# Expert tables moved from the expert block into routing, bias parts laid out for two-at-once rounding, in a decoder layer with 32 experts

**Profile.** The page is one execution under the profiler, slowest core; times in us unless marked ns, Lnnn a source line. Parts: engine busy times, 40 slices in busy tenths (PEclk is TensorE's granted clock), DMA queues, the critical chain, the costliest instruction groups (busy, mean ns, idle before and its releaser), DMA issues. The chain is left out here.

```text
span 1614.4 us, 26911 instructions
## 1 busy us (share of the span) xinstructions
PE 1451.6 (90%) x10237; PEld 954.5 (59%) x10237; DVE 988.9 (61%) x1308; ACT 671.1 (42%) x739; POOL 282.6 (18%) x242
## 2 busy tenths in 40 slices
PE   4999988989996399999999999999999999999990
PEld 4898853577754366566565564664665655646650
DVE  3589975765343867566565665675665656656744
ACT  4543354232213336346355354463463553544520
POOL 3002302314001012121121120220211211202200
PEclk9999998889997599999999999999999999999995
DMA  4222101000102589999999999999999999999976
GB/s 137 79 79 80 40 1 63 2 4 3 69 14 69 221 319 422 420 420 419 422 411 402 422 415 407 421 412 412 415 402 422 415 402 420 418 406 422 402 322 265
DMA packets 86195, 455.81 MB, mean 282 GB/s; under 512 B 13413, under 2 KB 27806, under 8 KB 36882
## 3 DMA queue, kind: packets, MB, share of 16 engines
q1 hardware_dynamic: 77808, 437.99, 67.2%
q0 software_dynamic: 7392, 16.79, 2.7%
q10 hardware_dynamic: 930, 0.10, 0.0%
HBM read 447.23 MB, written 16.78 MB: 287 GB/s over the span
## 5 line engine op out<-in xcount | busy, mean ns | idle before, releaser
L2276 DVE TENSOR_TENSOR weights_lo<-weights_raw,weights_hi 128x2048 fp32r<-128x2048 f32 x192 | 430.3, 2288 | 145.5 <-ACT weights_hi L2203 143.7
L2203 ACT ACTIVATE weights_hi<-weights_raw 128x2048 fp32r<-128x2048 f32 x192 | 357.8, 1905 | 44.8 <-DMA weights_raw<-in_exp_w_down 31.3
L2103 PE MATMUL bank<-weights_hi,gathered_parts 128*128 128x512 f32 x1024 | 256.8, 393 | 3.0 <-DVE gathered_parts L2283 3.0
L2123 PE MATMUL bank<-weights_raw,gathered_small 128*64 128x512 f32 x1024 | 230.3, 597 | 0.0
L2103 PEld LDWEIGHTS bank<-weights_hi,gathered_parts 128*128 128x128 f32 x1024 | 192.0, 189 | 52.3 <-issue 9.4
L2045 POOL TENSOR_TENSOR small<-small 128x1 f32<-128x1 f32 x48 | 57.2, 1192 | 821.8 <-DVE out_rows L2372 581.3
L2103 PE MATMUL bank<-weights_hi,activation_parts 128*128 128x512 f32 x512 | 138.3, 414 | 21.3 <-ACT weights_hi L2203 21.0
L2123 PEld LDWEIGHTS bank<-weights_raw,gathered_small 128*64 128x64 f32 x1024 | 69.3, 137 | 129.4 <-issue 125.5
L2103 PE MATMUL bank<-weights_lo,gathered_parts 128*128 128x512 f32 x512 | 137.3, 390 | 0.0
L2103 PEld LDWEIGHTS bank<-weights_hi,activation_parts 128*128 128x128 f32 x512 | 94.9, 195 | 54.7 <-ACT weights_hi L2203 30.6
L2123 PE MATMUL bank<-weights_raw,activation_small 128*64 128x512 f32 x512 | 120.4, 602 | 0.0
(11 more groups left out here) (458 smaller groups left out, 2075.6 us busy)
## 6 DMA issues: line engine op xcount, KB each, us to landing
weights_raw<-in_exp_w_gu SPq DMA_DIRECT2D x256, 1024.0 KB, 12.6
weights_raw<-in_exp_w_down SPq DMA_DIRECT2D x128, 1024.0 KB, 12.7
ring<-in_w_in SPq DMA_DIRECT2D x13, 1024.0 KB, 5.2
weights_raw<-y_rows SPq DMA_DIRECT2D x16, 512.0 KB, 9.7
w<-in_w_out SPq DMA_DIRECT2D x4, 1024.0 KB, 6.5
h<-in_x SPq DMA_DIRECT2D x4, 512.0 KB, 5.2
xn_rows<-xh SPq DMA_DIRECT2D x4, 512.0 KB, 2.6
out<-h SPq DMA_DIRECT2D x4, 512.0 KB, 6.1
```

The costliest lines, as they stand in the source:

```text
L2103: mm = MM(o[:, :], stationary, w[:, q, c0 + j * 512:c0 + (j + 1) * 512], start=first, stop=False)
L2123: mm = MM(o[SB * i:SB * (i + 1), :], stationary, w[:, 512 * i:512 * (i + 1)], start=first, stop=False)
L2203: C(w_hi[:, s % 4, :], raw8[:, j, :], ACT.Copy).then_inc(hi_ok, 1)
L2276: V.tensor_tensor(w_lo[:, s % 4, :], raw8[:, j, :], w_hi[:, s % 4, :].bitcast(F32), ALU.subtract).then_inc(lo_ok, 1)
```

**Old kernel.**

| | before |
|---|---|
| time, median of 3 runs | 1617.84 us (1617.71 to 1618.36) |
| the profiled execution | 1616.13 us, span 1614.4 us |
| PE busy | 1451.6 us (90%) |
| VectorE busy | 988.9 us (61%) |
| ScalarE busy | 671.1 us (42%) |
| DMA | 455.81 MB, mean 282 GB/s over the span |
| 510 to 524 us | PE busy 6.18, VectorE 5.97, ScalarE 5.28 us; PE clock 0.50; DMA share 0.38 |
| 538 to 553 us | PE busy 9.64, VectorE 10.62, ScalarE 8.28 us; PE clock 0.61; DMA share 0.55 |
| 553 to 565 us | PE busy 2.82, VectorE 10.73, ScalarE 6.35 us; PE clock 0.50; DMA share 0.14 |
| 565 to 580 us | PE busy 13.44, VectorE 13.44, ScalarE 10.07 us; PE clock 0.79; DMA share 0.89 |
| 640 to 700 us | PE busy 59.46, VectorE 37.06, ScalarE 28.20 us; PE clock 1.00; DMA share 1.01 |

**Computes.**

```python
def moe_ffn(xn, router_w, router_b, w_gu, b_gu, w_dn, b_dn):
    # 512 tokens, D = 1024, 32 experts, 4 per token, D_FF_EXPERT = 1024
    logits = (xt @ router_w + router_b).astype(jnp.float32)
    top_val, top_e = lax.top_k(logits, TOP_K_EXPERTS)
    gates = jax.nn.softmax(top_val, axis=-1)
    ...
    # tokens are grouped by expert into blocks of rows; blk_e is the expert of a block
    blk_e = jnp.clip(jnp.searchsorted(pend, jnp.arange(n_blk) * MOE_BLOCK, side="right"), 0, N_EXPERTS - 1)
    ...
    def expert_block(args):
        xblk, e = args
        hgu = xblk @ w_gu[e] + b_gu[e]
        glu = jnp.minimum(hgu[:, :D_FF_EXPERT], SWIGLU_LIMIT)
        lin = jnp.clip(hgu[:, D_FF_EXPERT:], -SWIGLU_LIMIT, SWIGLU_LIMIT)
        act = (lin + 1.0) * glu * jax.nn.sigmoid(SWIGLU_ALPHA * glu)
        return act @ w_dn[e] + b_dn[e]
```

**Patch.** In `route`, after the values of the tables are made and TensorE is released to build them, VectorE now makes the comparison tables, their sums, `eint` and `expert_is`. These instructions stood at the start of `experts`, are the same in form and number, and use the same memory. They stand ahead of the bias remainders. The bias parts change places: the highest part now lies in partitions 64 to 95, the middle one in 32 to 63, the lowest in 0 to 31. So each step works on partitions from 0 on: roundings of 96, 64 and 32 partitions in place of 96, 32, 32 and 32, subtractions of 64 and 32 in place of three of 32. The bias matmul adds all 96 partitions with the same selection, so the order of the parts does not matter to it.

```diff
--- before.py
+++ after.py
@@ -1753,6 +1753,10 @@
     vals = wide[:, 4096:4096 + 64 * NIT]
     m.ends, passed = w[:, 3840:3840 + 2 * NE], w[:, 3904:3904 + 2 * NE]
     ef0, first = w[:, 3968:3970], w[:, 3970:3971]
+    le_a = m.xt[:, 64:64 + NIT * 2 * NE].rearrange("p (b e) -> p b e", b=NIT)
+    le_b = m.xt[:, 2304:2304 + NIT * NE].rearrange("p (b e) -> p b e", b=NIT)
+    ef = m.xt[:, 3456:3456 + 2 * NIT]
+    past = m.xt[:, 3584:3584 + NIT]
     sem = m.sem
     rank_up, m_ok, v0_ok, g_ok = sem("ranks_up"), sem("choice_ready"), sem("top_ready"), sem("gates_up")
     m.bias_in, dch = sem("bias_loaded"), sem("route_dve_step")
@@ -1806,10 +1810,10 @@
                                          accum_out=gsum[:, t:t + 1])
                 a.then_inc(g_ok, 1)
             act.wait_ge(m.bias_in, 96)
-            for n, (lo, hi) in enumerate(((0, 96), (32, 64), (64, 96), (64, 96))):
+            for n, rows in enumerate((3 * NE, 2 * NE, NE)):
                 if n >= 1:
                     act.wait_ge(left, n)
-                nc.scalar.activation(m.bias[lo:hi, :], m.bias_raw[lo:hi, :], ACT.Copy).then_inc(cut, 1)
+                nc.scalar.activation(m.bias[0:rows, :], m.bias_raw[0:rows, :], ACT.Copy).then_inc(cut, 1)
 
         @block.vector
         def _(dve):
@@ -1890,10 +1894,22 @@
             V.tensor_tensor(val[:, :, 1, :].rearrange("p (n l) c -> p n l c", n=n),
                             at_col.rearrange("p (n l c) -> p n l c", n=n, l=2),
                             g.unsqueeze(2).unsqueeze(3).to_broadcast([P, n, 2, NIT]), ALU.mult).then_inc(vals_ok, 1)
-            for n, (lo, hi) in enumerate(((32, 64), (64, 96), (64, 96))):
-                dve.wait_ge(cut, (1, 1, 3)[n])
-                r = m.bias_raw[lo:hi, :]
-                V.tensor_tensor(r, r, m.bias[lo:hi, :], ALU.subtract).then_inc(left, 1)
+            be = [P, NIT, 2 * NE]
+            V.tensor_tensor(le_a, m.ends.unsqueeze(1).to_broadcast(be), m.iota[:, 0:NIT].unsqueeze(2).to_broadcast(be), ALU.is_le)
+            be = [P, NIT, NE]
+            link(V.tensor_tensor(le_b, m.b_end.unsqueeze(1).to_broadcast(be),
+                                 m.iota[:, 0:NIT].unsqueeze(2).to_broadcast(be), ALU.is_le))
+            V.tensor_reduce(ef[:, 0:NIT], le_a, AX.X, ALU.add)
+            link(V.tensor_reduce(ef[:, NIT:2 * NIT], le_b, AX.X, ALU.add))
+            link(V.tensor_scalar(past, ef[:, 0:NIT], float(NE), -float(NE), ALU.is_ge, ALU.mult))
+            link(V.tensor_tensor(ef[:, 0:NIT], ef[:, 0:NIT], past, ALU.add))
+            link(V.tensor_scalar(ef, ef, float(NE - 1), None, ALU.min))
+            link(V.tensor_copy(m.eint, ef))
+            link(V.tensor_scalar(m.expert_is, ef, m.pmod, None, ALU.is_equal))
+            for n, rows in enumerate((2 * NE, NE)):
+                dve.wait_ge(cut, n + 1)
+                r = m.bias_raw[0:rows, :]
+                V.tensor_tensor(r, r, m.bias[0:rows, :], ALU.subtract).then_inc(left, 1)
             dve.wait_ge(tab_up, 1)
             got = bank[2][:, 0:4 * NIT].rearrange("p (l v c) -> p l v c", l=2, v=2)
             V.tensor_copy(m.tab[:, 2:4, :], got[:, :, 1, :])
@@ -1941,10 +1957,6 @@
     y_dram = m.y_rows.rearrange("(k t p) d -> p t k d", k=TOPE, t=NT)
     parts = m.raw[:, :].rearrange("p (t k d) -> p t k d", t=NT, k=TOPE)
     wide = m.ring
-    le_a = m.xt[:, 64:64 + NIT * 2 * NE].rearrange("p (b e) -> p b e", b=NIT)
-    le_b = m.xt[:, 2304:2304 + NIT * NE].rearrange("p (b e) -> p b e", b=NIT)
-    ef = m.xt[:, 3456:3456 + 2 * NIT]
-    over = m.xt[:, 3584:3584 + NIT]
     sem = m.sem
     hi_ok, lo_ok, a_used, b_used = (sem(n) for n in (
         "weights_hi_ready", "weights_lo_ready", "split_weights_used", "plain_weights_used"))
@@ -2285,18 +2297,6 @@
 
             V.tensor_copy(ids, m.idx[:, :, 0]).then_inc(idx_ok, 1)
 
-            be = [P, NIT, 2 * NE]
-            V.tensor_tensor(le_a, m.ends.unsqueeze(1).to_broadcast(be), m.iota[:, 0:NIT].unsqueeze(2).to_broadcast(be), ALU.is_le)
-            be = [P, NIT, NE]
-            link(V.tensor_tensor(le_b, m.b_end.unsqueeze(1).to_broadcast(be),
-                                 m.iota[:, 0:NIT].unsqueeze(2).to_broadcast(be), ALU.is_le))
-            V.tensor_reduce(ef[:, 0:NIT], le_a, AX.X, ALU.add)
-            link(V.tensor_reduce(ef[:, NIT:2 * NIT], le_b, AX.X, ALU.add))
-            link(V.tensor_scalar(over, ef[:, 0:NIT], float(NE), -float(NE), ALU.is_ge, ALU.mult))
-            link(V.tensor_tensor(ef[:, 0:NIT], ef[:, 0:NIT], over, ALU.add))
-            link(V.tensor_scalar(ef, ef, float(NE - 1), None, ALU.min))
-            link(V.tensor_copy(m.eint, ef))
-            link(V.tensor_scalar(m.expert_is, ef, m.pmod, None, ALU.is_equal))
             dve.sem_inc(ids_ok, 1)
             dve.wait_ge(ready, 1)
             low_part(0, 0)
```

**Predicted.** It took the kernel as bound by the VectorE, ScalarE and gather chain before the expert loop, then by the loop's weight loads on DMA. +5.0 - 2.1 = +2.9 us gave 1620.6 us, range 1618.9 to 1622.2.

**Effect.** New time over old: 1.0024, so close to no change.

The changed kernel took 1620.2 us (median of 14 runs, 1618.55 to 1626.94), the kernel before 1617.43 us (14 runs, 1614.82 to 1619.23). The ratio is 1.0024, with a 95% interval of 1.0013 to 1.0034: slower by 0.24%, about 3.9 us (2.1 to 5.5). This ratio is not that of the two medians, which lie 2.8 us apart (1.0017); the later series are compared by the same kind of ratio. The profiled execution of the changed kernel took 1625.91 us, with a span of 1624.1 us, and is thus one of its longest; its span is 9.7 us above that of before, and a part of that lies where nothing was changed (last row of the table further down).

A forecast was written before the change was run, and what follows sets the result against it.

The forecast's parts named there:

- +5.0 us in the routing block: End of the routing block: 8.5 us of expert tables join its closing chain, so it ends 5.0 us later, at about 557.7.
- A change within 0.2%: Whole kernel: time within 0.2% of before, chance 0.61; slower had 0.35 and faster 0.04.
- its terms, listed as 20.7 us: Routing chain from 536.93: 8.5 tables + 3.35 subtraction + 2.79 + 3.38 + 2.79 = 20.7 us, against 15.7 before.
- The bias layout: Routing chain: dropping one subtraction and one rounding does not pay for the 8.5 us of tables put into it.
- The head start of 2.1 us: Expert block: VectorE free 8.5 us earlier, row remainders end near 564.0, first expert matmul at about 564.5, not 566.56.
- Its own rival: Expert block: gathers and transposes hold the first matmul at its old distance, all 5.0 us stay, 1622.9 us; no own chance.
- The forecast's premise: Expert loop: weight loads keep DMA busy from 600 us, first rounds released by TensorE, so first-matmul shifts reach the end.

**Why the prediction was right, and where one step missed.**

The main cause of the slower time is that 8.5 us of VectorE work, the tables of experts, were put into the chain of VectorE and ScalarE that ends the routing block: the block ends 5.0 us later, 8.5 us for the tables less 3.4 us that the bias layout gives back. The forecast was 1620.6 us, a little slower, as the sum of +5.0 us in the routing block and -2.1 us at the start of the expert block. The first series gave 1620.2 us against 1617.43 (ratio 1.0024, 1.0013 to 1.0034). The size came out close, but one of the two terms has the wrong sign in both traces of the changed kernel, and a second series gave 1624.24 us against 1617.13 (ratio 1.0047, 1.0029 to 1.0065), above the forecast range. A change within 0.2% was given 61%; the first ratio lies just outside that, with an interval that reaches inside, and the second lies outside with all of its interval.

**Main cause: right.** The move puts 8.5 us of VectorE work ahead of the bias remainders, in the chain in which VectorE and ScalarE take turns and which ends the routing block. Neither waits for TensorE there: TensorE's tables end 9.8 us before ScalarE's last rounding (551.09 against 560.90). The forecast was that the block would grow by 5.0 us (its terms, listed as 20.7 us, add up to 20.8, which would be 5.1); from ScalarE's table load to its last rounding it grew from 41.3 to 46.3 us in both traces. With the tables moved and the old bias layout kept, the kernel took 1625.24 us against 1617.13, about 8.9 us slower by the ratio, and VectorE's first instruction of the next block came 8.4 us later. The idea that work is free while TensorE makes its tables fails here because the engine that does the work is the one that is late.

**The bias layout: right, and a gain.** The forecast's chain is shorter by one subtraction, 3.4 us. The rounding that is dropped too gives nothing, as it ran beside a subtraction (540.31 to 543.07, while VectorE subtracted until 543.66). Alone, with the tables left in the expert block, the new layout made the kernel 3.1 us faster (1614.7 us against 1617.13, ratio 0.9981, 0.9968 to 0.9994), with 2.6 us in the trace, as TensorE's tables then become the last thing waited for. Inside the full change it is worth the whole 3.4 us: 50.90 us of routing without it, 47.52 with it. Of all kernels timed here, the one with the new layout and without the move is the only one faster than before.

**The head start of 2.1 us: missed.** The step said that the first weight remainder waits until the gathers are issued, ends before the transposed rows come, and lets the first expert matmul start 2.1 us earlier in its block. By this the remainder would start 4.9 us after VectorE's copy of the row numbers. It started 2.6 us after it, while the first gather was still being issued (remainder from 564.72, issue from 564.31 to 565.59). Its end at 567.01 freed a buffer, and SyncE issued the loop's first 1 MB weight load at 567.24, ahead of the end of the second gather's issue at 567.89; the forecast had no term for that load. The gather took 8.0 us to land in place of 3.9; TensorE waited 3.00 us for it, and the matmul came 0.9 us later in its block, 13.65 us after the copy and not 12.72. With the weight loads held until both gathers had landed, the gather took 4.4 us and the matmul came at 10.60 us: the forecast 2.1 us, to the tenth. The Trainium skill, page "DMA: Bandwidth & Descriptors", section "Queues, rings and completion order", says that each DMA engine takes turns between the queues it has work for, a packet at a time. If so, a load in one queue delays a gather in another, and the traces agree: 8.0 us with the load beside it, 4.4 and 3.9 without.

So the traces add up to 5.0 + 0.9 = 5.9 us, while the first timed series gave 3.9 (2.1 to 5.5) and the second 7.6 (4.7 to 10.5). The forecast's +2.9 came near the first by luck as much as by its sum. Its own rival, in which the first matmul keeps its distance from the start of the block and all 5.0 us stay, is nearer to both traces (13.65 and 13.46 us against 12.72 before).

**Where the tables would have cost less.** With the tables between the two bias subtractions, where VectorE idled 2.83 us for ScalarE, the routing block was 2.9 us shorter than in the changed kernel, and the time 1619.4 us against 1617.97 (ratio 1.0009, 0.9998 to 1.0021). The instructions are the same, so in the trace this difference comes from their place in the chain. The times point the same way, but the two kernels were not timed side by side on one chip.

**What stays open.** How much of TensorE's 3 us wait for the gather reaches the end is not settled. Holding the loads took 1624.24 to 1622.51 us on one chip, with intervals that overlap; with the tables between the subtractions it took 1619.40 to 1619.76 on the other. The wait is gone in both traces, and the loop after it is no longer than elsewhere: from the first expert matmul to TensorE's last it takes 1011.6 us in both, against 1009.1 to 1012.3 in the other six. So no trace shows where the gain would be lost, nor why the times with held loads lie some 2 us above what their traces give; two profiles of one kernel already differ by 3.2 us in that loop. The forecast's premise was that a shift of the first expert matmul reaches the end almost one to one. For shifts of the whole block it fits (+8.8 us in the trace and +8.9 in time with the tables moved alone, -2.6 and -3.1 with the bias layout alone); for the wait for the gather it is not shown.

**What to carry to other kernels.**

Work moved onto an engine "while another is busy" costs its full length when the receiving engine ends the block, as the 8.5 us did here: look for what the barrier waits for last, not for who is idle. If two engines alternate, put extra work where the receiver waits for the other; the same 8.5 us cost 2.9 us less there. And follow what an earlier release triggers: here it let a 1 MB load start beside a small gather that TensorE was waiting for, so price the transfers that will overlap before counting a head start.

**What the runs showed of the hardware.**

Subtractions of 3072 columns take 3.35 us on 64 partitions as on 32, and roundings on ScalarE 2.76 us on 96, 64 or 32, so handling two or three parts side by side took no longer than one.

The second gather (2 KB rows) took 7.4 to 8.0 us to land in the four traces in which a weight load was issued beside it, and 3.9 to 4.4 us in the four in which none was.

GpSimd's issue of the second gather took 2.00 us while VectorE subtracted two SBUF inputs (564.72 to 567.01) and 1.00 us before, when a reduction of one input ran. The Trainium skill, page "GPSIMD Engine Reference", section "1. Specifications", names VectorE instructions with two SBUF inputs as ones that contend with GpSimd; the two issue times agree with it, but it was not isolated here.

The part of the kernel that no edit touched, up to ScalarE's table load, ended anywhere from 510.45 to 515.63 us in eight traces. The granted clock over the first 510 us goes roughly with that: here the changed kernel run again (515.63), the kernel before (511.34) and the tables between with loads held (510.45), each in one line.

```profile
0.00:510.00 510.00, 452.88 (x5683) 347.82 (x5683) 315.86 (x674) 180.09 (x327) 95.87 (x126) 0.93 0.15 47
...
0.00:510.00 510.00, 448.17 (x5685) 344.53 (x5685) 315.01 (x678) 180.04 (x327) 98.40 (x126) 0.94 0.15 48
...
0.00:510.00 510.00, 446.42 (x5685) 342.92 (x5685) 314.80 (x678) 179.94 (x327) 98.38 (x126) 0.95 0.15 48
```

The columns are the stretch, its length, the busy time of PE, PEld, VectorE, ScalarE and GpSimd, the clock as a share of full speed, the DMA share and GB/s. All three traces with the full change, loads held or not, are at the late end (514.60 to 515.63, clock 0.93), the other five between 510.45 and 513.27 (0.94 to 0.95); whether that is chance was not tried. This scatter of some 5 us is about as large as the effect under study. So single profiled spans, 9.7 us apart here, say little, and a comparison by stretches, or of a dozen runs, is needed.
